# Eight of 28 projection units as plain float32 products instead of split products

### What does this kernel compute?

```python
h = _rmsnorm(x, norm_mix[l])
p = h @ w_in[l]
gdn_qkv, gdn_z, gdn_b, gdn_a, rwkv_p, gate_a, gate_b = _split(p, IN_WIDTHS)
y_a = _gdn_branch(gdn_qkv, gdn_z, gdn_b, gdn_a, ...)
y_b = _rwkv7_branch(rwkv_p, ...)      # rwkv_p holds r, k, v and the low-rank parts
merged = (jax.nn.sigmoid(gate_a) * (y_a @ proj_a[l])
          + jax.nn.sigmoid(gate_b) * (y_b @ proj_b[l]))
x = x + merged @ w_out[l]
x = x + _moe(_rmsnorm(x, norm_ffn[l]), ...)   # router, top 4 of 32 experts
return _rmsnorm(x, norm_final)
```

### Which lines change?

Units 20 to 27 (the four of the values, `rv`, and the four of the branch gate, `gb`) are computed with one float32 product for each tile, from the weights as loaded and the input as it is. Their rounding on ScalarE and their subtraction on GpSimd are gone, and TensorE waits for their weights' DMA instead of the subtraction. Units 0 to 19 stay split. The counts that the late projections wait for are lowered by the eight units that no longer signal.

```diff
--- before.py
+++ after.py
@@ -259,6 +259,8 @@
         def kind(n):
             return UNITS[n][0]
 
+        SPLIT = 20
+
         def unit_read(n):
 
             if n < CONVS + MIXES:
@@ -426,7 +428,10 @@
 
             def unit(n):
 
-                pe.wait_ge(S("low_ready"), n + 1)
+                if n < SPLIT:
+                    pe.wait_ge(S("low_ready"), n + 1)
+                else:
+                    pe.wait_ge(S(f"panel_in{n % 4}"), 16 * (n // 4 + 1))
                 if n >= 4:
                     pe.wait_ge(*unit_read(n - 4))
                 else:
@@ -434,6 +439,9 @@
                 for f in range(2):
                     for k in range(KT):
                         out = ps[:, 4 + n % 4, T * f:T * (f + 1)]
+                        if n >= SPLIT:
+                            ins = mm(out, uw[n % 4][:, k, P * f:P * (f + 1)], hT[:, k, :], start=k == 0, stop=k == KT - 1)
+                            continue
                         wh, wl = high[n % 3][:, k, P * f:P * (f + 1)], uw_r[n % 4][:, k, P * f:P * (f + 1)]
                         mm(out, wh, hTh[:, k, :], start=k == 0, stop=False)
                         mm(out, wh, hTl[:, k, :], start=False, stop=False)
@@ -804,7 +812,7 @@
 
             def branch(u, yh, yl):
 
-                pe.wait_ge(S("low_ready"), 24 + u + 1)
+                pe.wait_ge(S("low_ready"), SPLIT - 4 + u + 1)
                 for f in range(2):
                     for k in range(KT):
                         if u == 4 and f == 0 and k % 2 == 0:
@@ -840,7 +848,7 @@
             for n in range(2):
                 for half in range(2):
                     hp = 8 + 2 * n + half
-                    pe.wait_ge(S("low_ready"), 24 + hp + 1)
+                    pe.wait_ge(S("low_ready"), SPLIT - 4 + hp + 1)
                     for c in range(NT):
                         for k in range(KT):
                             if hp == 8 and c == 0 and k % 2 == 0:
@@ -1029,7 +1037,7 @@
                     for f in range(2):
                         ins = af(R[3][:, at + T * f:at + T * (f + 1)], ps[:, b, T * f:T * (f + 1)], ACT.Copy, scale=par[:, 8 + 72 + blk0 + f:8 + 72 + blk0 + f + 1])
                     ins.then_inc(S("act_first"), 1)
-                    if n + 3 < len(UNITS):
+                    if n + 3 < SPLIT:
                         take_high(n + 3)
                     act.wait_ge(S("dve_free"), n + 1)
                     af(R[3][:, at + 512:at + 1024], R[3][:, at:at + 512], ACT.Sigmoid).then_inc(S("conv_sig"), 1)
@@ -1717,7 +1725,7 @@
 
             pool.wait_ge(S("input_high"), 1)
             Q.tensor_tensor(hTl, hT, hTh.bitcast(F32), ALU.subtract).then_inc(S("input_low"), 1)
-            for n in range(len(UNITS)):
+            for n in range(SPLIT):
                 pool.wait_ge(S("high_ready"), n + 1)
                 Q.tensor_tensor(uw_r[n % 4], uw[n % 4], high[n % 3].bitcast(F32), ALU.subtract).then_inc(S("low_ready"), 1)
 
@@ -1733,7 +1741,7 @@
 
             for hp in range(4, 12):
                 q, half = hp // 2, hp % 2
-                pool.wait_ge(S("high_ready"), 24 + hp + 1)
+                pool.wait_ge(S("high_ready"), SPLIT - 4 + hp + 1)
                 w, low = (r[late_slot[q]][:, :, T * half:T * (half + 1)] for r in (panel, panel_r))
                 Q.tensor_tensor(low, w, high2[hp % 3].bitcast(F32), ALU.subtract).then_inc(S("low_ready"), 1)
```

### What does the profiler show before the change?

How to read it: one execution, slowest core, us unless ns; L and a number is a source line. 1 busy time by engine, 2 the same in 40 slices (tenths; PEclk the granted TensorE clock), 3 DMA queues, 4 the chain that set the end, 5 groups by cost and what they waited for, 6 DMA issues and landing times.

```text
span 1636.0 us, 23142 instructions
## 1 busy us (share of the span) xinstructions
PE 1493.8 (91%) x9930; PEld 856.0 (52%) x9930; DVE 502.1 (31%) x938; ACT 297.2 (18%) x469; POOL 175.9 (11%) x44
## 2 busy tenths in 40 slices
PE   6997779999999987899999999999999999999997
PEld 6996558989888777533333333333333333333332
DVE  3880111567361233322221212212222122122222
ACT  4563234434121122000000000000000000000001
POOL 4774333000000143000000000000000000000000
PEclk9998779999998989699999999999999999999999
DMA  6552223011001564199999999999999999999993
GB/s 226 157 176 81 77 78 103 3 53 54 27 28 30 186 260 181 53 403 426 427 428 428 427 427 428 428 425 429 428 428 426 429 428 426 428 428 428 426 428 142
DMA packets 78280, 462.08 MB, mean 282 GB/s; under 512 B 5625, under 2 KB 48044, under 8 KB 53517
## 3 DMA queue, kind: packets, MB, share of 16 engines
q1 hardware_dynamic: 78221, 461.20, 69.2%
HBM read 460.13 MB, written 1.05 MB: 282 GB/s over the span
## 4 chain that ended last, share of the span: by engine, by line
PE 50%; DMA 41%; DVE 4%; ACT 3%; issue 1%; SPq 0%; DVEq 0%; ACTq 0%
DMA scr<-in_w_gate_up 41%; PE ps L915 11%; PE ps L617 5%; PE ps L438 3%; PE ps L439 3%; PE ps L440 3%; PE ps L945 3%; PE ps L559 2%; PE ps L567 2%; PE ps L464 1%; ACT scr_r L991 1%; PE ps L462 1%; PE ps L922 1%; PE ps L424 1%; DVE scr L1498 1%
## 5 line engine op out<-in xcount | busy, mean ns | idle before, releaser
L915 PE MATMUL ps<-ring,arena 128*64 128x512 f32 x1536 | 345.6, 597 | 10.3 <-DMA ring<-in_w_gate_up 10.3
L915 PEld LDWEIGHTS ps<-ring,arena 128*64 128x64 f32 x1536 | 107.1, 137 | 232.0 <-issue 196.8
L945 PE MATMUL ps<-scr,arena 128*64 128x512 f32 x1024 | 226.8, 595 | 0.0
L1256 ACT ACTIVATE arena<-arena 128x512 f32<-128x512 f32 x32 | 20.2, 630 | 876.0 <-DVE arena L1674 876.0
L1674 DVE TENSOR_SCALAR arena<-ps 128x512 f32<-128x512 f32 x32 | 22.1, 692 | 442.7 <-PE ps L922 442.7
L945 PEld LDWEIGHTS ps<-scr,arena 128*64 128x64 f32 x1024 | 70.7, 137 | 152.2 <-issue 127.9
L915 PE MATMUL ps<-scr,arena 128*64 128x512 f32 x512 | 116.6, 597 | 31.7 <-DMA scr<-in_w_gate_up 31.7
L1722 POOL TENSOR_TENSOR ring_r<-ring,scr_r 128x2048 fp32r<-128x2048 f32 x28 | 128.7, 4600 | 120.6 <-ACT scr_r L991 120.6
L438 PE MATMUL ps<-scr_r 128*128 128x256 f32 x448 | 133.4, 298 | 0.0
L439 PE MATMUL ps<-scr_r 128*128 128x256 f32 x448 | 129.4, 289 | 0.0
L440 PE MATMUL ps<-scr_r,ring_r 128*128 128x256 f32 x448 | 129.0, 288 | 0.0
(11 more groups left out here) (367 smaller groups left out, 1714.0 us busy)
## 6 DMA issues: line engine op xcount, KB each, us to landing
ring<-in_w_gate_up SPq DMA_DIRECT2D x96, 2048.0 KB, 24.4
scr<-in_w_down SPq DMA_DIRECT2D x64, 2048.0 KB, 20.9
scr<-in_w_gate_up SPq DMA_DIRECT2D x32, 2048.0 KB, 25.9
ring<-in_w_in SPq DMA_DIRECT2D x37, 1024.0 KB, 5.2
ring<-in_proj_a SPq DMA_DIRECT2D x4, 1024.0 KB, 5.1
ring<-in_proj_b SPq DMA_DIRECT2D x2, 2048.0 KB, 8.5
ring<-in_w_out SPq DMA_DIRECT2D x2, 2048.0 KB, 9.4
x<-in_x SPq DMA_DIRECT2D x2, 1024.0 KB, 7.6
```

The lines of the kernel that those rows point to most:

```text
L915: ins = mm(ps[s, 4 + n % 2, :], xgT[:, par_, k, 64 * q:64 * q + 64], gu_slot(k // 2)[:, 2048 * (k % 2) + 512 * n:2048 * (k % 2) + 512 * (n ...
L945: ins = mm(ps[64 * n:64 * n + 64, 6, :], actT[:, j, 64 * h:64 * h + 64], dn_slot(h)[:, j, 512 * n:512 * (n + 1)], start=h == 0 and j == 0, ...
```

### How fast was the old version?

| what | before |
|---|---|
| median of three runs (lowest to highest) | 1638.8 us (1636.5 to 1644.6) |
| profiled execution: time, span | 1637.81 us, 1636.0 us |
| TensorE matmul busy, share of the span | 1493.8 us, 91% |
| ScalarE, GpSimd busy | 297.2 us, 175.9 us |
| chain that ended last, by engine | PE 50%, DMA 41%, DVE 4%, ACT 3% |
| GpSimd's 28 subtractions (L1722) | 128.7 us, 4600 ns each |
| mean granted TensorE clock | 0.961 |
| PE busy and clock, 209.2 to 224.3 us (15.1 us) | 11.63 us, 0.77 |
| PE busy and clock, 240 to 253 us (13 us) | 10.34 us, 0.74 |
| PE busy and clock, 253 to 260 us (7 us) | 7.00 us, 1.00 |

### What did the forecast say?

TensorE was taken to bound the kernel where the change acts: eight longer units add 8.4 us, the removed copies save 0.3 us, so 8.1 us slower, 1646.9 us, range 1641 to 1651 us.

### What happened to the run time?

Change in run time: +0.98%.

The changed kernel takes 1655.2 us (median of four runs, 1654.9 to 1656.1) against 1638.2 us (median of four runs, 1636.5 to 1644.6) for the kernel before: 1.0098 of the time before, 95% interval 1.0075 to 1.0122. It is 17 us slower, about twice what was forecast and above the range of 1641 to 1651 us.

What follows compares the result with a forecast made beforehand.

Steps and rivals of the forecast that it cites:

- The direction: Whole kernel: chances 0.48 for slower, 0.48 for within half a per cent, 0.04 for faster.
- the cost of a unit: TensorE, units 20 to 27: each plain unit about 1.05 us longer than a split one, 8.4 us for eight.
- the clock's share: TensorE's granted clock: where a dip falls on units 20 and 21 may move a microsecond or two.
- the 5.86 us of the split unit: A split unit's 48 single-pass products on TensorE, from 254.01 us to about 259.87 us.
- the 6.91 us of the plain one: A late plain float32 unit already in the kernel: 16 products in 32 records.
- The copies on ScalarE: Serial head rounds: without the 1.91 us copy the exponential starts perhaps 0.05 us sooner, about 0.3 us over five rounds.
- VectorE's finish: Head rounds: binds the exponential at 210.86 us; if it moved up too, five rounds would lose 8.7 us, giving 1638.5 us.
- a shift reaches the end nearly whole: After the last units: a chain to the experts, weight loads waiting for earlier stages, passes the delay on nearly whole.

### Why was the prediction wrong?

The forecast was slower by 8.1 us, 1646.9 us; 17 us was measured. The 17 us are 9.3 us of longer TensorE work and, for the most part of the rest, later work that ran at half clock and did not before. The direction was right, the cost of a unit was a little too small, and the clock's share was far too small.

- **The main cause, its larger part: a plain unit holds TensorE longer, where TensorE sets the pace.** This was forecast at 1.05 us for a unit and measured at 1.16 us: from one low-rank group to the next it is 8.16 us after and 7.00 us before, 9.3 us over eight units instead of 8.4. The two figures behind the forecast were not read alike: the 5.86 us of the split unit, from its first product to its last, count a slow first step in, and the 6.91 us of the plain one do not. By steady steps it is 48 x 0.12 us = 5.76 us against 6.91 us; behind a low-rank group a plain unit takes 7.10 us.
- **The copies on ScalarE bring nothing when they go.** Here 0.3 us was forecast, and about nothing came. The head rounds stay as they were (broadcast product at 212.14 us against 211.81 us), since VectorE's finish, 210.86 us before, had bound the exponential as tightly as the copy. A kernel that kept all copies and subtractions and split products, but held TensorE as long with ten extra products in each of the eight units, took 1655.1 us, the same as the change.
- **The step that failed is the clock, sized at "a microsecond or two" and looked for only in units 20 and 21.** The delay moved untouched work against the clock's falls. The idle gap of 1.4 us behind unit 26 and that of 1.9 us behind the first inverse are the same before and after, but only after does the granted clock fall to 0.50 behind them. The eight instructions behind the first gap took 6.04 us instead of 3.70 us, the first products behind the second 3.76 us instead of 2.02 us. With the first gap filled by products that fit into it the changed kernel took 1651.8 us, with both filled 1647.8 us, 7.4 us less than without. The 9.7 us that remain over the kernel before are close to the longer units' 9.3 us, but other half-clock stretches further on, some gained and some lost, are in that figure, and it was not split up further.
- **That a shift reaches the end nearly whole** was right for the experts: the delay was 17.4 us where they begin and 17.2 us at the end. But it was taken for certain that the work ahead of them would run as before, and that is what failed: behind unit 26 the delay was 8.9 us, at a later fill unit 19.6 us.

The loss does not need the plain products: through the plain units from 252 to 290 us the clock stands at 1.00, and the split kernel with the extra products lost the same. Nor does it simply grow with the delay: 84 extra products ahead of the first gap gave 1651.7 us, less than the 1655.1 us of 80 spread over the eight units, and the clock stayed at 1.00 behind both gaps. At these two places it was enough to move the gap, by whatever work, to bring the fall or to take it away. But delays close to each other gave both outcomes: the first products behind the first inverse started 13.2 us later than before in the changed kernel and met the fall, and 13.5 us later in a split kernel with 86 extra products and did not. Which delays meet a fall was not worked out, and each kernel was traced in one execution only. For the work further on, such as the products behind the second inverse, which lost 3.3 us in the run with 84 products, the forecasts failed, and what sets those falls stays open.

### What carries over to other kernels?

Where TensorE sets the pace, count products by their step in the trace and not by their number: 16 plain float32 products of two records each cost more than 48 single-pass ones (6.9 against 5.8 us). When a change moves a long stage by some microseconds, compare the granted clock of the stages behind it and ask what a fall would cost at each; here it nearly doubled the cost of the change. A gap where TensorE waits anyway can be filled with products into an idle bank, and here that was worth 3.4 us at the first gap and 4.0 us at the second.

### What did the runs show of the hardware?

An idle gap of 1.4 us was followed by 6.8 us at half clock in one kernel and by none in another that differs from it only in how many extra products stand ahead of the gap and behind it (86 and 84 in all). At the two places the stretches came or went whole as the gaps were moved or filled; filling the two gaps took 3.4 and 4.0 us off the time.

Not every fall stands behind an idle gap. In the kernel before, TensorE is busy for all of the 2 us in which the clock begins to fall here (2.00 of 2.00 us), and its products stand back to back in the chain from 422.72 us on:

```profile
428.00:430.00 2.00, 2.00 (x10) 0.70 0.00 0
430.00:432.00 2.00, 2.00 (x7) 0.50 0.00 0
```

The Trainium skill, page "TensorE: Matmul & The Clock Gate", section "Part 1: The HAM clock gate", states that the watch on TensorE's activity, by which the clock is set, runs freely and does not start anew with a kernel. The traces fit that as far as they go: the same gap met a fall after a delay of 8.5 us and none after 11.0 us; whether the watch starts with the kernel no run here shows.
